# Two-layer decoder trunk on eight cores: four gated tiles, later casts, sums kept in PSUM, and smaller first pieces of x

## The edit

Five things change. (1) In layer 1, g has four tiles in place of two; the two new ones are tiles that layer 2 uses for turned rows. The turned tiles stay two. (2) In the first three units of layer 2 (`seed`), ScalarE copies the first product from PSUM into the PSUM bank in which the sixth is accumulated, so that two VectorE sums and the addition for the last output go, and ScalarE copies stand in their places. The products come in another order. (3) In layer 1, the LayerNorm of blocks 1 and 2 is recorded 2 and 4 us of TensorE work later, and the cast of x1 is recorded 2.5 us after the step that makes it; the transpose and the next load of residual rows follow the cast. (4) The last block of layer 2 takes the same LayerNorm steps (`center`, `scale` on VectorE) as the others, in place of a path over ScalarE, VectorE and GpSimd; the small product c(12) goes. (5) The first strip of x comes in eight pieces of 2 K-blocks, and the first head's groups on it run in chunks of 2.

```diff
-        def wino7(W, X, fm, tm, fin):
+        def wino7(W, X, fm, tm, fin, seed=False):
...
+            def copy(o, wr, b):
+                P.op("act", lambda e: e.activation(out=o, in_=pb[b][:, :], func=AF.Copy), reads=bank(b), writes=wr)
+
             def done(k, b):
                 tt = lambda o, a: P.op("dve", lambda e: e.tensor_tensor(out=o.ap, in0=pb[b][:, :], in1=a.ap, op=ALU.add), reads=bank(b) + a.r, writes=o.r)
                 if k == 1:
-                    P.op("act", lambda e: e.activation(out=T.ap, in_=pb[b][:, :], func=AF.Copy), reads=bank(b), writes=T.r)
+                    copy(*((pb[y][:, :], bank(y)) if seed else (T.ap, T.r)), b)
                 elif k == 6:
-                    tt(T, T)
+                    copy(T.ap, T.r, b) if seed else tt(T, T)
                 elif k == 7:
-                    tt(U, T)
+                    copy(U.ap, U.r, b) if seed else tt(U, T)
...
                 else:
-                    fin(12, b, T)
-            return [product(k, b, f) for k, b, f in ((1, x, True), (6, y, True), (7, h, True), (2, x, False), (5, y, True), (4, h, False), (3, y, False))]
+                    fin(12, b, None if seed else T)
+            if seed:
+                order = ((1, x, True), (7, h, True), (6, y, False), (2, x, False), (5, y, False), (4, h, False), (3, y, False))
+            else:
+                order = ((1, x, True), (6, y, True), (7, h, True), (2, x, False), (5, y, True), (4, h, False), (3, y, False))
+            return [product(k, b, f) for k, b, f in order]
...
-        gtok = [V("M", oG + s * 512, 512) for s in range(2)]
+        gtok = [V("M", oG + s * 512, 512) for s in range(2)] + gt1
...
             gi = cnt["g"] % 2
-            g = gtok[gi]
+            g = gtok[cnt["g"] % 4]
...
-                        sc.after(2500, lambda: epi_ln(li, b))
+                        sc.after(2500 + (0 if li else {1: 2000, 2: 4000}.get(b, 0)), lambda: epi_ln(li, b))
...
-            P.op("pool", lambda e: e.tensor_tensor(out=c(12), in0=c(10), in1=c(15), op=ALU.mult), reads=rc(10, 11) + rc(15, 16), writes=rc(12, 13))
...
-                leave(lo, hi)
-
-            def norm(lo, hi):
...
-            def weigh(lo, hi):
...
-            def shift(lo, hi, eng):
...
-            def leave(lo, hi):
                 if li == 0:
-                    xb = xbf[b % 2]
-                    P.op("act", lambda e: e.activation(out=xb.ap[:, lo:hi], in_=x.ap[:, lo:hi], func=AF.Copy), reads=x.rr(lo, hi), writes=xb.rr(lo, hi))
+                    sc.after(2500, lambda: cast(lo, hi))
                 if hi % 1024 == 0:
...
-                    elif hf == 1:
-                        x1_tr(b)
-                    if hf == 1 and li == 0 and 0 < b < 13:
-                        load_res(0, b + 3)
...
+            def cast(lo, hi):
+                xb = xbf[b % 2]
+                P.op("act", lambda e: e.activation(out=xb.ap[:, lo:hi], in_=x.ap[:, lo:hi], func=AF.Copy), reads=x.rr(lo, hi), writes=xb.rr(lo, hi))
+                if hi == 2048:
+                    x1_tr(b)
+                    if 0 < b < 13:
+                        load_res(0, b + 3)
             for n in range(4):
-                lo = n * 512
-                if li == 0 or b < 15:
...
-                pool = n in (1, 3)
-                sc.after(2200 + 900 * n, lambda lo=lo: norm(lo, lo + 512))
-                sc.after(3200 + 1000 * n, lambda lo=lo: weigh(lo, lo + 512))
-                sc.after(4200 + 1350 * n, lambda lo=lo, pool=pool: shift(lo, lo + 512, "pool" if pool else "dve"))
-                sc.after(5800 + 1350 * n, lambda lo=lo: leave(lo, lo + 512))
+                sc.after(500 + 900 * n, lambda n=n: center(n * 512, n * 512 + 512))
+                sc.after(4100 + 900 * n, lambda n=n: scale(n * 512, n * 512 + 512))
...
-            return wino7(wun[4 * u + kind], xq[p], kind < 2, tm, fin)
+            return wino7(wun[4 * u + kind], xq[p], kind < 2, tm, fin, u == 0 and p == 0 and kind < 3)
...
         for c in range(4):
             load_w0c(c)
-            load_strip(0, c, 4)
+            load_strip(0, 2 * c, 8)
+            load_strip(0, 2 * c + 1, 8)
...
-            gs = [fox_qk(0, 0, tc, 4), fox_qk(0, 1, tc, 4)] + [fox_vz(0, b, 4) for b in range(4 * tc, 4 * tc + 4)]
+            ch = 4 if tc else 2
+            gs = [fox_qk(0, 0, tc, ch), fox_qk(0, 1, tc, ch)] + [fox_vz(0, b, ch) for b in range(4 * tc, 4 * tc + 4)]
```

More of the change, by code:

```diff
@@ L858, in scale @@
                      reads=x.rr(lo, hi) + rc(15, 16) + bb.rr(lo, hi), writes=x.rr(lo, hi))
-                leave(lo, hi)
-            def norm(lo, hi):
-                P.op("act", lambda e: e.activation(out=x.ap[:, lo:hi], in_=x.ap[:, lo:hi], func=AF.Identity, scale=c(15), bias=c(12)),
-                     reads=x.rr(lo, hi) + rc(12, 13) + rc(15, 16), writes=x.rr(lo, hi))
-            def weigh(lo, hi):
-                P.op("dve", lambda e: e.tensor_tensor(out=x.ap[:, lo:hi], in0=x.ap[:, lo:hi], in1=g.ap[:, lo:hi], op=ALU.mult),
-                     reads=x.rr(lo, hi) + g.rr(lo, hi), writes=x.rr(lo, hi))
-            def shift(lo, hi, eng):
-                P.op(eng, lambda e: e.tensor_tensor(out=x.ap[:, lo:hi], in0=x.ap[:, lo:hi], in1=bb.ap[:, lo:hi], op=ALU.add),
-                     reads=x.rr(lo, hi) + bb.rr(lo, hi), writes=x.rr(lo, hi))
-            def leave(lo, hi):
                 if li == 0:
-                    xb = xbf[b % 2]
-                    P.op("act", lambda e: e.activation(out=xb.ap[:, lo:hi], in_=x.ap[:, lo:hi], func=AF.Copy), reads=x.rr(lo, hi), writes=xb.rr(lo, hi))
+                    sc.after(2500, lambda: cast(lo, hi))
                 if hi % 1024 == 0:
@@ L882, in leave @@
                         out_dmas.append(o)
-                    elif hf == 1:
-                        x1_tr(b)
-                    if hf == 1 and li == 0 and 0 < b < 13:
-                        load_res(0, b + 3)
                     if hf == 1 and li == 1 and b < 8:
                         sc.after(5000, lambda: load_res(1, b + 8))
-            for n in range(4):
-                lo = n * 512
-                if li == 0 or b < 15:
-                    sc.after(500 + 900 * n, lambda lo=lo: center(lo, lo + 512))
-                    sc.after(4100 + 900 * n, lambda lo=lo: scale(lo, lo + 512))
-                    continue
-                pool = n in (1, 3)
-                sc.after(2200 + 900 * n, lambda lo=lo: norm(lo, lo + 512))
-                sc.after(3200 + 1000 * n, lambda lo=lo: weigh(lo, lo + 512))
-                sc.after(4200 + 1350 * n, lambda lo=lo, pool=pool: shift(lo, lo + 512, "pool" if pool else "dve"))
-                sc.after(5800 + 1350 * n, lambda lo=lo: leave(lo, lo + 512))
+            def cast(lo, hi):
[5 more added lines that the diff above has]
+                        load_res(0, b + 3)
+            for n in range(4):
+                sc.after(500 + 900 * n, lambda n=n: center(n * 512, n * 512 + 512))
+                sc.after(4100 + 900 * n, lambda n=n: scale(n * 512, n * 512 + 512))
         def x1_tr(b):
@@ L1359, in build_program @@
         for tc in range(4):
-            gs = [fox_qk(0, 0, tc, 4), fox_qk(0, 1, tc, 4)] + [fox_vz(0, b, 4) for b in range(4 * tc, 4 * tc + 4)]
+            ch = 4 if tc else 2
+            gs = [fox_qk(0, 0, tc, ch), fox_qk(0, 1, tc, ch)] + [fox_vz(0, b, ch) for b in range(4 * tc, 4 * tc + 4)]
             if tc < 3:
-                F = [g[c] for c in range(4) for g in gs]
+                F = [g[c] for c in range(16 // ch) for g in gs]
             else:
```

## The computation

```python
def fox_mixer(h, w_in, b_f, w_out):
    q, k, v, z, f = split(h @ w_in)
    c = cumsum(log_sigmoid(f + b_f))
    s = q @ k.T * scale + c_t - c_s            # causal
    o = softmax(s) @ v
    return (o * silu(z)) @ w_out

def diff_mixer(h, ...):
    q, k, v, z = split(h @ w_in)               # two maps of q and k per head
    p = softmax(q @ k.T * scale + bias)        # causal, T5 bias by distance
    o = (p[0] - lam * p[1]) @ v
    o = rms_norm(o) * subln_g * (1 - lambda_init)
    return (o * silu(z)) @ w_out

for i in range(2):
    x = layer_norm(ALPHA * x + mixer(x), ln_g[i], ln_b[i])
```

## Where the time went without the edit

| what | value |
|---|---|
| median of three runs | 2700.79 us (2699.55 to 2702.69) |
| the profiled execution's own time | 2702.67 us |
| span of its slowest core (core 5) | 2701.1 us |
| spans of the 8 cores | 2691.3 to 2701.1 us |
| TensorE matmul busy | 2574.3 us (95%) |
| VectorE, ScalarE, GpSimd busy | 1517.8 us (56%), 1275.3 us (47%), 396.6 us (15%) |
| first strips: waits for DMA that end at 32.4 and at 70.0 us, on the chain that ended last | 27.03 us and 1.85 us |
| TensorE idle, 1140 to 1160 us (LayerNorm of layer 1, first blocks) | 4.77 us |
| TensorE idle, 1323 to 1335, 1350 to 1380, 1400 to 1440 us (first units of layer 2) | 4.61, 2.19 and 1.03 us |
| one VectorE sum in `wino7` (L538, 128x512) | 688 ns |
| one `center` step of LayerNorm (L853, 128x512) | 746 ns |
| last matmul ends, last VectorE step ends, last GpSimd addition ends | about 2686.6, 2696.31 and 2698.02 us |

### Profiler output for the unedited kernel

One profiled execution on the slowest core, in us unless ns is written; L12 is line 12 of the kernel. 1 busy time (PEld: TensorE's weight loads), 2 busy tenths in 40 slices (PEclk: granted clock), 3 DMA queues, 4 the chain that ended last, 5 costly groups with the idle time before them and its releaser, 6 DMA issues.

```text
span 2701.1 us, 72140 instructions; the slowest of 8 cores (2691.3 to 2701.1 us)
## 1 busy us (share of the span) xinstructions
PE 2574.3 (95%) x25252; PEld 1784.8 (66%) x25252; DVE 1517.8 (56%) x3590; ACT 1275.3 (47%) x3284; POOL 396.6 (15%) x745
## 2 busy tenths in 40 slices
PE   7899999999999997999999999999999999989997
PEld 4677777777777776554466666767676767575443
DVE  2544444444444443456757576767675767564765
ACT  0455555555555564353325454444444445546122
POOL 2000000000000000001103232323232324222101
PEclk9999999999999998999999999999999999999999
DMA  9232222222332238589634445454544544257731
GB/s 157 44 65 50 49 50 50 49 50 49 53 56 54 51 63 158 173 219 240 160 56 74 82 75 87 76 86 79 85 80 80 83 82 68 48 107 200 244 139 79
DMA packets 315347, 253.13 MB, mean 94 GB/s; under 512 B 223984, under 2 KB 256624, under 8 KB 310128
## 3 DMA queue, kind: packets, MB, share of 16 engines
q0 software_dynamic: 46208, 94.55, 22.9%
q1 hardware_dynamic: 268784, 153.96, 22.8%
HBM read 239.81 MB, written 49.15 MB: 107 GB/s over the span
## 4 chain that ended last, share of the span: by engine, by line
PE 85%; DVE 5%; issue 4%; DMA 3%; ACT 2%; POOL 0%; DVEq 0%; SPq 0%; ACTq 0%; another core or an unknown queue 0%; POOLq 0%
PE pb L527 26%; PE pb L512 26%; PE pb L340 17%; PE pb L697 4%; PE pb L682 4%; PE pb L1194 4%; PE pb L1085 4%; DMA M<-M 1%; ACT M L1127 1%; DMA A<-xs 1%; DVE M L853 1%; DVE M L556 1%; PE pb L1179 0%; DMA gtd<-M 0%; DVE M L1010 0%
## 5 line engine op out<-in xcount | busy, mean ns | idle before, releaser
L685 ACT ACTIVATE M<-pb,M 128x256 bf16<-128x256 f32 (+1 forms) x1152 | 522.9, 462 | 419.5 <-PE pb L697 336.8
L512 PE MATMUL pb<-B,M 128*128 128x512 bf16 x1848 | 502.6, 383 | 7.5 <-DVE M L787 4.6
L527 PE MATMUL pb<-M,B 128*128 128x128 bf16 x7392 | 505.4, 220 | 0.3 <-DVE M L538 0.3
L527 PEld LDWEIGHTS pb<-M,B 128*128 128x128 bf16 x7392 | 448.3, 98 | 12.2 <-issue 0.7
L527 PE MATMUL pb<-M,A 128*128 128x128 bf16 x6304 | 439.7, 219 | 4.5 <-DVE M L563 3.6
L512 PE MATMUL pb<-A,M 128*128 128x512 bf16 x1576 | 424.2, 380 | 8.0 <-DVE M L556 8.0
L527 PEld LDWEIGHTS pb<-M,A 128*128 128x128 bf16 x6304 | 382.1, 98 | 18.6 <-issue 5.4
L697 PE MATMUL pb<-M 128*128 128x129 bf16 x2176 | 312.9, 221 | 15.7 <-DVE M L689 14.7
L563 DVE TENSOR_TENSOR M<-pb,M 128x512 bf16<-128x512 f32 x246 | 169.6, 690 | 273.8 <-PE pb L682 131.6
L682 PE MATMUL pb<-M 128*128 128x256 bf16 (+1 forms) x1152 | 308.0, 268 | 7.8 <-ACT M L685 6.4
L1127 ACT ACTIVATE M<-pb 128x512 bf16<-128x512 f32 (+3 forms) x512 | 263.2, 531 | 37.6 <-PE pb L1085 30.5
(11 more groups left out here) (149 smaller groups left out, 2790.7 us busy)
## 6 DMA issues: line engine op xcount, KB each, us to landing
M<-w1s POOLq DMA_DIRECT2D x128, 256.0 KB, 4.9
M<-w0s POOLq DMA_DIRECT2D x30, 1024.0 KB, 10.4
M<-x SPq DMA_DIRECT2D x15, 1024.0 KB, 6.4
x1d<-M SPq DMA_DIRECT2D x30, 512.0 KB, 3.1
gtd<-M SPq DMA_DIRECT2D x238, 64.0 KB, 1.7
M<-x1d SPq DMA_DIRECT2D x10, 1024.0 KB, 7.1
y<-M SPq DMA_DIRECT2D x20, 512.0 KB, 3.9
B<-w1o POOLq DMA_DIRECT2D x4, 2048.0 KB, 30.5
```

Of the source, the lines that this page charges most:

```text
L512: ins = e.matmul(pb[b][:, :], lhsT=Ws.ap[:, kc * 128:kc * 128 + 128], rhs=Xs.ap[:, kc * 512:kc * 512 + 512], start=(first and kc == 0), st ...
L527: ins = e.matmul(pb[b][:, kk * 128:(kk + 1) * 128], lhsT=Xs.ap[:, kc * 512 + kk * 128:kc * 512 + kk * 128 + 128], rhs=Ws.ap[:, kc * 128:kc ...
L685: P.op("act", lambda e: e.activation(out=pt.ap[:, 0:w], in_=pb[s][:, 0:w], func=AF.Exp, bias=bs.ap[:, j * 8 + I:j * 8 + I + 1], scale=SCAL ...
```

## Forecast, written ahead of the run

TensorE, busy 95% of the span, was taken to set the time, so its idle stretches at the seams counted; gains of 12 + 4 + 3 + 2.5 = 21.5 us gave 2679 us, predicted as 2680 us, range 2665 to 2693.

## Timing with the edit

The edit saved 0.81% of the run time.

The changed kernel took 2680.16 us (median), the kernel before 2700.92 us beside it. The ratio is 0.9919 with a 95% interval of 0.9900 to 0.9939: 0.8% faster. Its profiled execution took 2680.87 us; the span of its slowest core (core 3) is 2679.3 us.

What follows compares the result with a forecast made beforehand.

Steps and rivals of the forecast that it cites:

- The tiles: Seam of layer 1's last head and output-weight load: four gated tiles spare VectorE's waits; up to 21 us removed, 12 counted.
- The later LayerNorm and casts: Later LayerNorm of blocks 1 and 2 and later casts act where TensorE idles 4.8 us at reduced clock; 4 us counted.
- The copies in PSUM: Start of layer 2: three VectorE sums of 0.69 us go from each of three units, beside TensorE idle; 3 us counted.
- The smaller first pieces: First strip of x: TensorE only reaches the wait for the last strip sooner, which ends at 70.0 us regardless; nothing gained.
- The end: Last block of layer 2: eight VectorE steps finish about 2695.5 us instead of GpSimd's last addition at 2698.0; 2.5 us.

## Afterwards

### Why the prediction was right, and where its terms were off

The forecast was 2680 us with a range of 2665 to 2693; 2680.16 us was measured. The main cause is the four gated tiles, into which VectorE writes normalised and gated attention blocks and which a DMA transpose then reads: put into the kernel before by themselves, they took it from 2702.27 us to 2688.40 us (ratio 0.9949, 0.9929 to 0.9968), about two thirds of the gain. Of the parts of the sum, some were too small and some too large.

**The tiles, counted at 12 us, gave some 13.** The prediction said that VectorE stood before the writes of the gated tiles until slow DMA transposes had read them, that up to 21 us of stopped or slowed TensorE would go (its rows give 16.4 us of idle time and, by the granted clocks, 5.6 us of lost speed), and that part would be lost again because the loads behind the transposes come late. That is what happened: VectorE waited 23.4 us for the transposes before and 0.6 us in the changed kernel. With the tiles alone the mean span of the cores fell by 13.2 us: the output projection of layer 1 starts 21.0 us earlier and then takes 7.0 us longer. What takes it back is the load of the first residual rows. SyncE issues it behind three rounds of transpose and store, each of 10 to 11 us, so that on the slowest core of the changed kernel it goes out at 1074.7 us, about as late as before the change (1073.7 us), and lands at 1082.7 us. TensorE idles 7 us there (3.9 to 7.2 us over the cores) and runs at a granted clock of 0.66 from 1080 to 1090 us. Moving just these two loads ahead of the last transpose removed the stop and made the projection 6.3 us shorter (241.9 to 235.6 us), with the DMA engines still full or nearly so (share 1.10 and 0.96 from 1050 to 1090 us). The mean of the cores fell by 4.8 us over three runs of each (2673.9 to 2669.1 us); of that the slowest core, which sets the time, shows 2.3 us in the median, which the intervals don't resolve.

The Trainium skill, TensorE: Matmul & The Clock Gate, section "Architectural detail: the array is 16× 32×32, not 1× 128×128", says that the queues of ScalarE and VectorE are strictly first in, first out. The traces agree: in the kernel before TensorE waited 11.0 us for causal masks of VectorE that stood behind tile writes, and with the tiles alone ScalarE's exponentials stood behind casts that waited up to 2.69 us.

**The later LayerNorm and casts, counted at 4 us, gave about 6.** The output projection takes 247.8 us with the tiles alone and 241.9 us in the changed kernel. The place was right, the size too small, because the prediction took the idle time alone (4.8 us) and less than that, and not the lowered clock beside it: with the tiles alone TensorE idles 3.9 us there and has a granted clock of 0.83 from 1130 to 1140 us. In the changed kernel with the casts put back, so that only the LayerNorm of blocks 1 and 2 comes later, the projection takes 245.0 us; with that LayerNorm put back and only the casts later, 247.7 us. So the later LayerNorm by itself gives about half, the later casts by themselves nothing, and both together all of it. The delay of the LayerNorm brings VectorE's backlog down, the delay of the casts then lets exponentials pass in ScalarE's order.

**The copies in PSUM, counted at 3 us, gave nothing that shows.** In three units of layer 2 ScalarE copies stand in place of VectorE sums, beside which TensorE idled 7.8 us. This step failed: it took idle time near the sums as idle time caused by the sums. In the kernel before, the largest stop in that stretch, 4.6 us, was a wait for VectorE's residual additions of the last blocks, which the copies do not touch; it is 4.8 us after. Of the smaller stops, one now waits 2.1 us for a ScalarE copy. From the last matmul of the first projection to the second projection it takes 1106.2 us before, 1107.1 us after, and 1106.8 us in the run that took out the copies and the small pieces. In the run with the casts as before, which keeps the copies, no core waits for that ScalarE copy, and the stretch takes 1105.0 us. So the later casts may take back some of what the copies give; no run here separates the two.

**The smaller first pieces, counted at nothing, cost about 2 us at the first head.** They are eight loads in place of four for the first of four strips of x. The prediction said that the wait for the last strip ends at the same time whatever TensorE does. It left out that the loads behind the pieces go out later: GpSimd spends about 0.53 us on each load, the last two strips' loads go out from 10.10 us in place of 8.01, and TensorE's last wait for them ends at 71.2 us in place of 69.9, on the mean of the cores. The first head ends at 89.7 us in place of 87.7. In the three kernels with four pieces this mean lies between 87.7 and 87.9 us, in the five with eight between 89.6 and 91.5 (the two above 91 us are of a later series of runs). Whether the later issue is all of the 2 us was not tested, and in the whole time the effect is inside the interval.

**The end, counted at 2.5 us, gave 3.3.** The last block's LayerNorm runs on VectorE alone, and not over three engines. From the last matmul to the end it takes 15.0 us before and 11.7 us after. VectorE's eight steps took 5.3 us, less than the 6.0 that eight mean durations of 0.746 us make, because the records of steps that follow one another overlap a little: four of them take 2.74 us.

So the sum was right partly by luck: about 3 us too much for the copies stand against 2 us too little for the LayerNorm and casts, nearly 1 us too little at the end and 1 us for the tiles, with the 2 us that the pieces cost on top. The parts add up to about 20 us; the mean span fell by 21.6, so that 1 to 2 us are in no part.

### What to carry to other kernels

An in-order engine that waits for a buffer stops everything behind it: look for what TensorE needs next (a mask, an exponential, a residual row) and stands in the same queue behind an operation whose data come late. When such a wait is removed, look at what is queued behind the same slow chain, because that is where the next stop comes; here it took back 7 of 21 us. Idle time beside an operation is no evidence that the operation causes it: read which wait ended last before counting it as a gain.

### What the hardware showed that was not expected

A DMA transpose of 64 KB took 9.6 to 11.2 us while the DMA engines were full (DMA share 1.06 to 1.10, 161 to 184 GB/s), and 18.8 us when two loads of 1 MB were issued just ahead of it. The median over the 342 transposes M<-M of the whole changed kernel, whatever their size, is 3.3 us from issue to landing. The Trainium skill, DMA: Bandwidth & Descriptors, section "Latency and other measured facts", gives 261 GB/s as the effective bandwidth of a DMA transpose with a non-contiguous middle dimension; by that figure the movement would take an estimated 0.25 us. No transpose in this stretch comes near it, and the measured times decide. Where in the path the time goes was not separated.
